# VectorE waits for GpSimd's first gather before it splits the first expert chunk, half a chunk at a time; TensorE waits for half chunks

**Trace summary.** The page is one execution under the profiler, slowest core; times in us unless marked ns, Lnnn a source line. Parts: engine busy times, 40 slices in busy tenths (PEclk is TensorE's granted clock), DMA queues, the critical chain, the costliest instruction groups (busy, mean ns, idle before and its releaser), DMA issues.

```text
span 1714.2 us, 20811 instructions
## 1 busy us (share of the span) xinstructions
PE 1636.8 (95%) x7914; PEld 1159.7 (68%) x7914; DVE 1398.9 (82%) x1324; ACT 1103.3 (64%) x855; POOL 172.6 (10%) x125
## 2 busy tenths in 40 slices
PE   4999989999999589999999999999999999999996
PEld 1788988888887456666666666666666666666664
DVE  3589999874344679899889898998898989989987
ACT  5255565535123467777777777777778777777775
POOL 2001101000000000120210101201101101012010
PEclk9999999999999789999999999999999999999998
DMA  9832211223243699999999999999999999999994
GB/s 379 330 111 78 67 38 50 74 75 89 85 131 129 270 342 373 388 371 378 384 371 381 383 374 391 365 383 387 368 382 378 380 390 368 377 389 371 376 384 151
DMA packets 142614, 492.59 MB, mean 287 GB/s; under 512 B 11306, under 2 KB 23754, under 8 KB 139505
## 3 DMA queue, kind: packets, MB, share of 16 engines
q1 hardware_dynamic: 137280, 475.75, 73.8%
q0 software_dynamic: 3824, 11.09, 2.9%
q10 hardware_dynamic: 1472, 5.25, 0.8%
HBM read 478.91 MB, written 13.16 MB: 287 GB/s over the span
## 4 chain that ended last, share of the span: by engine, by line
PE 80%; DMA 1%; DVE 1%; ACT 1%; another core or an unknown queue 0%; issue 0%; POOLq 0%; POOL 0%; DVEq 0%; ACTq 0%
PE ps L2004 61%; PE ps L1817 13%; PE ps L1878 2%; PE ps L1930 1%; PE ps L1983 1%; DMA xn_dram<-ring 1%; PE ps L1916 1%; PE ps L1977 0%; DMA ya<-xn_dram,idx_t 0%; DVE ring L1636 0%; PE ps L1751 0%; PE ps L1830 0%; DMA ring<-in_w_out 0%; DVE ring L1182 0%
## 5 line engine op out<-in xcount | busy, mean ns | idle before, releaser
L1556 DVE TENSOR_TENSOR ring_lo<-ring,w_hi 128x2048 fp32r<-128x2048 f32 x384 | 872.1, 2288 | 109.8 <-ACT w_hi L990 109.8
L990 ACT ACTIVATE w_hi<-ring 128x2048 fp32r<-128x2048 f32 x384 | 735.0, 1919 | 258.8 <-PE ps L2004 258.6
L2004 PE MATMUL ps<-w_hi,xe_hi 128*80 128x512 f32 x1024 | 402.9, 393 | 2.1 <-DVE xe_lo L1619 2.1
L2004 PE MATMUL ps<-ring_lo,xe_hi 128*80 128x512 f32 x1024 | 402.2, 393 | 0.0
L2004 PE MATMUL ps<-w_hi,xe_lo 128*80 128x512 f32 x1024 | 400.5, 391 | 0.0
L2004 PEld LDWEIGHTS ps<-w_hi,xe_hi 128*80 128x80 f32 x1024 | 151.6, 148 | 86.2 <-issue 2.7
L2004 PEld LDWEIGHTS ps<-w_hi,xe_lo 128*80 128x80 f32 x1024 | 151.6, 148 | 84.3 <-issue 0.4
L2004 PEld LDWEIGHTS ps<-ring_lo,xe_hi 128*80 128x80 f32 x1024 | 151.7, 148 | 81.1 <-issue 0.4
L2004 PE MATMUL ps<-w_hi,h_hi 128*80 128x512 f32 x512 | 203.1, 397 | 0.0
L2004 PE MATMUL ps<-ring_lo,h_hi 128*80 128x512 f32 x512 | 201.1, 393 | 0.0
L2004 PE MATMUL ps<-w_hi,h_lo 128*80 128x512 f32 x512 | 201.1, 393 | 0.0
(11 more groups left out here) (285 smaller groups left out, 1950.5 us busy)
## 6 DMA issues: line engine op xcount, KB each, us to landing
ring<-in_w_e SPq DMA_DIRECT2D x192, 2048.0 KB, 9.1
ring<-in_w_mod SPq DMA_DIRECT2D x24, 1024.0 KB, 14.8
ring<-in_w_in SPq DMA_DIRECT2D x12, 1024.0 KB, 5.2
ring<-in_w_in SPq DMA_DIRECT2D x16, 512.0 KB, 3.7
xr<-in_x_sample SPq DMA_DIRECT2D x8, 512.0 KB, 5.4
ring<-in_w_rnn_out SPq DMA_DIRECT2D x8, 512.0 KB, 3.8
ring<-in_w_conv_out SPq DMA_DIRECT2D x8, 512.0 KB, 3.8
ring<-in_w_out SPq DMA_DIRECT2D x8, 512.0 KB, 4.3
```

Of the source, the lines that this page charges most:

```text
L990: eng.activation(w_hi[m % 2][:, 2 * half:2 * half + 2, :], chunk(m)[:, 2 * half:2 * half + 2, :], ACT.Copy).then_inc(unit_hi, 1)
L1556: eng.tensor_tensor(w_lo(m)[:, 2 * half:2 * half + 2, :], w, w_hi[m % 2][:, 2 * half:2 * half + 2, :].bitcast(F32), ALU.subtract)\
L2004: ins = eng.matmul(ps[0:CAP, bank + b, :], x[:, k0 + kk, :], w[:, kk, 512 * b:512 * b + 512], start=first and kk == 0 and n == 0, stop=las ...
```

**Starting point.**

| what | value |
|---|---|
| time, median of 3 runs | 1715.66 us (1714.91 to 1716.01) |
| profiled execution: span from first to last instruction | 1714.2 us (the median time is 1715.66) |
| TensorE matmuls busy | 1636.8 us, 95% |
| VectorE busy | 1398.9 us, 82% |
| ScalarE busy | 1103.3 us, 64% |
| GpSimd busy | 172.6 us, 10% |
| mean granted TensorE clock | 0.983 |
| expert matmuls (L2004) on the chain that ended last | 61% of the span |

**Reference program.**

```python
# D_MODEL 1024, D_FF_E 2048, N_EXPERTS 16, all float32; cap = 2 * n / 16: 64 latent and 16 context tokens of each expert
def ec_moe(v, w_router, w_e1, w_e3, w_e2):
    affin = jax.nn.softmax(v @ w_router, axis=-1)
    g, idx = lax.top_k(jnp.swapaxes(affin, 1, 2), cap)
    xe = jax.vmap(lambda xb, ib: xb[ib])(v, idx)                 # gather the rows that each expert picked
    hdn = jax.nn.silu(jnp.einsum('becd,edf->becf', xe, w_e1)) * jnp.einsum('becd,edf->becf', xe, w_e3)
    ye = jnp.einsum('becf,efd->becd', hdn, w_e2) * g[..., None]
    out = jax.vmap(lambda ib, yb: jnp.zeros((n, D), yb.dtype).at[ib.reshape(-1)].add(yb.reshape(-1, D)))(idx, ye)
    return out

x = x + g2 * ec_moe(rmsnorm(x, norm2_g) * (1 + sc2) + sh2, w_router, w_e1, w_e3, w_e2)
y = rmsnorm(x, final_norm_g)
```

**Modification.** GpSimd issues the first gather once the latent indices have been written (`idx_ready` 1 instead of 3; the context indices were written just before them), and then writes a small memset that increments a new semaphore, `gather_issued`. VectorE waits for that semaphore, splits the first half of chunk 0, takes the first expert's rows, and splits the second half of chunk 0 behind them. TensorE waits for `unit_split` before each half chunk, in all experts, instead of once before each whole chunk. A copy of one column of `idx_t` that nothing reads is gone, and the counts of `idx_ready` are one less.

```diff
-        idx_t = sb("idx_t", [CAP, E + 1], U32)
+        idx_t = sb("idx_t", [CAP, E], U32)
...
+        gather_issued = sem("gather_issued")
...  GpSimd
-            eng.wait_ge(idx_ready, 3)
             eng.wait_ge(rows_stored, 16 * 2 * NT)
+            eng.wait_ge(idx_ready, 1)
             eng.indirect_dma_start(out=xe, out_offset=None, in_=xn_dram,
                                    in_offset=bass.IndirectOffsetOnAxis(ap=idx_t[:, 0:1], axis=0)).then_inc(xe_loaded, 16)
+            eng.memset(idx_s[:, :], 0).then_inc(gather_issued, 1)
             step.restart()
...
-            eng.wait_ge(idx_ready, 4)
+            eng.wait_ge(idx_ready, 3)
...  VectorE
             eng.tensor_copy(gate_t[CAP_S:CAP, :], ps[CAP_S:CAP, 0, CAP + R_PROMPT:CAP + R_PROMPT + E]).then_inc(idx_ready, 1)
-            eng.tensor_copy(idx_t[:, E:E + 1], idx_t[:, E - 1:E]).then_inc(idx_ready, 1)
-            eng.wait_ge(idx_ready, 3)
+            eng.wait_ge(idx_ready, 2)
             eng.wait_ge(rows_ready, 1)
...
-            def split_piece(i, m):
+            def split_piece(i, m, halves=(0, 1)):
 
-                for half in range(2):
+                for half in halves:
                     w = chunk(m)[:, 2 * half:2 * half + 2, :]
                     eng.wait_ge(unit_hi, units(i, m, half))
...
             eng.tensor_scalar(idx_out[:, 0:1], idx_t[0:CAP_S, E - 1:E], float(NP), None, ALU.subtract).then_inc(idx_ready, 1)
-            split_piece(0, 0)
+            eng.wait_ge(gather_issued, 1)
+            split_piece(0, 0, (0,))
             eng.wait_ge(xe_tables, 1)
...
             step.restart()
+            split_piece(0, 0, (1,))
             split_piece(0, 1)
             with eng.Fori(0, E - 1) as i:
                 dve_expert(i, False)
...  TensorE
-            eng.wait_ge(idx_ready, 3)
+            eng.wait_ge(idx_ready, 2)
             eng.wait_ge(xe_loaded, 16)
...
                 def rows_times(m, bank, x_hi, x_lo, k0, first, last_one):
 
-                    eng.wait_ge(unit_split, units(i, m))
                     for kk in range(4):
+                        if kk % 2 == 0:
+                            eng.wait_ge(unit_split, units(i, m, kk // 2))
                         for b in range(2):
```

**Predicted.** TensorE waits for the first gather, then bounds the experts' loop, so the start's gain should reach the end. Issue ending 4.8 us earlier, less 0.5 landing and 0.3 clock, gives 4.0 us: 1711.7 us, between 1710.4 and 1713.8.

**After the run.** Change in run time: -0.16%.

The changed kernel takes 1713.3 us (median of 20 runs, 1711.92 to 1715.37) against 1716.14 us (20 runs, 1714.75 to 1718.75) for the kernel before: ratio 0.9984, 95% interval 0.9978 to 0.999. That is 2.8 us less, between 1.7 and 3.8 us. It lies in the forecast's range, 1.6 us above its point of 1711.7, and it is short of the 0.2% that the forecast gave 0.66.

A forecast was written before the change was run, and what follows sets the result against it.

The forecast's parts named there:

- the 0.2% that the forecast gave 0.66: Whole kernel: faster by over 0.2%, that is below 1712.2 us, with chance 0.66.
- The length of the issue: GpSimd's first gather: with VectorE held back its issue takes about 0.93 us instead of 5.15, 4.2 us less.
- An earlier start of the issue: GpSimd's first gather: the earlier semaphore lets its issue start about 0.6 us sooner.
- The landing: First gather's rows on the way to TensorE: weight loads still run beside it, so 0.5 us is taken off.
- The slow landing: First gather among weight loads: lands after 7.1 to 8.8 us; with other costs, about 1 us or no gain, 1715 us.
- Splitting the second half of the first chunk behind the rows: VectorE at the first expert: 2.25 us, needed only 4.19 us after TensorE's first matmul, so it costs nothing.
- TensorE's added waits: Experts' loop: the waits lie ahead of data long ready and cost nothing.
- The low clock at the restart: TensorE's restart after the pause: the clock may rise a little later against the work, 0.3 us taken off.

**Why the kernel became 2.8 us faster, and not 4.0.**

**The main cause.** In the kernel before, GpSimd's issue of the first gather lay under two splits of VectorE and took 5.15 us, while TensorE had nothing to do but to wait for the rows. Both parts of the change take splits away from it. With the hold alone (VectorE waits until the gather is issued, then splits the whole chunk) the issue took 1.00 us and the kernel 1713.86 us, 2.25 us less than before. With the change less this hold (half a chunk ahead of the rows, the other half behind them) the issue took 2.77 us and the kernel 1713.62 us, 2.5 us less. With both it took 1.00 us and 1713.3 us, 2.8 us less. TensorE's waits for half chunks alone gave 1716.26 us against 1716.11 us beside it: nothing. The intervals of the three gains overlap widely (0.3 to 3.4, 0.9 to 3.9 and 1.7 to 3.8 us), so that their times can't be told apart: either part alone brings most of the gain, and together they bring hardly more. The Trainium skill, in "SBUF — State Buffer", section "SBUF: two separate sides", says that GpSimd and VectorE share a pair of ports which one of them holds for a whole instruction, also where VectorE has two inputs in SBUF and GpSimd reads SBUF, and of VectorE's two-port modes it says that a GpSimd which is locked out can't write a DMA's descriptors. The split has two inputs in SBUF, and the traces show that the issue is held under it as well: it ended 0.87 to 0.88 us after VectorE's last split, whether one or two lay on it, and took 1.00 us with none. That the ports are the reason was not tested.

**The length of the issue** was forecast to fall from 5.15 to 0.93 us, on the ground that the later gathers, the same instruction, take 933 ns in the median. This step held: 1.00 us.

**An earlier start of the issue**, 0.6 us, because the gather waits for an earlier signal, was a miss: nothing came of it. The issue began 2.54 us after TensorE turned the top-k, where it was 2.55 us before the change, and in both kernels 0.87 to 0.88 us after the indices were written. The forecast took the distance from the signal to the start (0.3 us in the kernel before) for a constant, and it grew to 0.87 us. VectorE's short instructions in between are not the reason: with VectorE held from the write of the indices on, the start still came 0.88 us after it. What else sets this start was not found.

**The landing** was a mis-sized term. The forecast allowed 0.5 us for sharing the DMA engines with the weight loads, a figure that it took from no row. In the profiled run of the change it was 0.78 us (3.79 us from the issue's end to the rows, 3.01 before). With VectorE held earlier, from the write of the indices on, it was 1.8 us (4.79 us), with the hold alone 2.0 us (4.98). The slow landing that the forecast named as the way to almost no gain, 7.1 to 8.8 us from the issue's start as in the later gathers, did not come: the rows were there 4.8 us after it in the changed kernel, and 6.0 us with the hold alone.

Four chunks of 2 MB are asked for ahead of the top-k, and a gather that is issued while they are under way comes in with their tail: 27.6 to 28.1 us after the first of them was issued, in all four kernels that had this order of loads and a shortened issue. (Without the hold this is also 3.1 us after the issue's end: there the two limits fall together, which is why the longer issue cost so little.) The packets show it: in the three traces with a 1.00 us issue and four loads ahead of it, the gather's first packet came 1.0, 1.8 and 2.0 us after the issue's end, and each time 24.8 to 25.1 us after the first load; in the kernel before, it came 0.6 us after the issue's end. Asking for the fourth chunk behind the gather made that 0.6 us again, brought the rows 3.16 us after the issue's end and the kernel to 1711.45 us, 4.5 us below the kernel before and 1.8 us below the same kernel without the hold. So it is the loads that held the rows: with one of them out of the way the kernel gained 1.7 us more. That this makes 4.5 us in all, even more than the 4.0 us of the forecast, is in part luck by the profiled runs. Their spans differ by 4.4 us (1714.2 and 1709.8); 4.0 us of it were won between the turn of the top-k and the rows and 1.2 us lost again in the experts' loop, while 1.65 us were won ahead of the top-k, 1.0 us of them before the first weight load, where nothing had been changed. The Trainium skill, "DMA: Bandwidth & Descriptors", section "Queues, rings and completion order", says that each DMA engine takes turns between its queues, packet by packet. No such turns show in the first 2.0 us behind the issue with the hold alone: 203 packets of the loads ran there, and none of the gather.

**The sum for the profiled pair**: 4.15 us off the issue, less 0.78 us of landing, is 3.37 us; measured between the turn of the top-k and the rows 10.71 - 7.33 = 3.38 us. The medians differ by only 2.8 us. A likely reason is that the distance between the loads and the top-k is not the same in every execution. In the two profiled ones the last 16 router matmuls took 2.51 and 2.59 us, since the granted clock fell to 0.50 among them, and the top-k came 20.2 to 20.3 us after the first load. In all six other traces these matmuls took 1.86 us at full clock, and it came 19.6 us after the first load, so the loads were 0.65 us less far when the gather was issued. In the three of them with this order of loads and a shortened issue the rows came 8.3 to 8.5 us after the turn of the top-k, a gain of 2.2 to 2.4 us. The measured 2.8 us lies between 2.2 and 3.4. How often each of the two cases occurs was not measured, so this part is argued and not shown.

**Splitting the second half of the first chunk behind the rows costs nothing**, as forecast: in the changed kernel VectorE began it at 605.00 us and needed 2.3 us, and TensorE, which took 12 matmuls of the first half first, came to it near 609 us. Nor do TensorE's added waits: with them alone the stretch from the first expert matmul to the last chunk took 1073.65 us, without them 1073.87.

**The low clock at the restart** was to take 0.3 us. In the profiled pair it took nothing more (mean granted clock 0.85 and 0.86 over the first 10 us of expert matmuls). But in the traces of all five other kernels with a shortened issue it was 0.70 to 0.79, and the stretch from the first expert matmul to the last chunk was 0.4 to 1.2 us longer than in the kernel before. So this term may have been sized too small as well, and a part of the missing gain may be its. What it comes to on average can't be read from one trace of each.

**What to carry to other kernels.**

When a DMA that GpSimd issues is on the critical path, look at how long its issue lasts beside a later one of the same instruction, and at which of VectorE's instructions ends just before it does; a short hold of VectorE can then cost less than it brings, as here. Before summing the gain, look at what the DMA engines do in the stretch into which the transfer moves: here the hold was worth 1.8 us with the engines free and next to nothing behind four weight loads, the last of which was not needed yet. Where two parts of a change cure the same wait, run each alone, since the sum of their forecasts counts the wait twice.

**What the runs showed of the hardware that was not expected.**

The start of an indirect DMA on GpSimd did not follow its signal: in all eight traces it came 0.87 to 0.90 us after the write of the indices and 2.54 to 2.56 us after the turn of the top-k, also where GpSimd waited for a signal that came only 0.30 us before the start.

A gather issued on GpSimd while the weight loads filled the DMA engines moved nothing at first: its first packet came up to 2.0 us after its issue had ended, against 0.6 us with the engines idle.

After the pause TensorE ran at half of its clock (0.50 granted, the lower of the two levels, 1.2 GHz) for very different times. Over the first 10 us of expert matmuls the mean granted clock was 0.85 and 0.86 in three traces and 0.70 to 0.79 in five, which comes, as an estimate from these means, to 2.8 to 6.0 us at 0.50; and the stretch from the first expert matmul to the last chunk was 1073.6 to 1073.9 us in the former and 1074.3 to 1075.1 us in the latter. So the two extremes differ by 1.5 us, more than the half waits and the early signal together are worth. Of the three traces, two are those with the long issue; of the six with a shortened one, five are in the slower group. Whether TensorE's earlier restart is the reason was not tested.
